# Moving operands at odd multiples of 32 bytes, and a feed-forward loop written out

**Trace summary.** One profiled execution on the slowest core, in us unless ns is written; L12 is line 12 of the kernel. 1 busy time (PEld: TensorE's weight loads), 2 busy tenths in 40 slices (PEclk: granted clock), 3 DMA queues, 4 the chain that ended last, 5 costly groups with the idle time before them and its releaser, 6 DMA issues. The chain is left out here.

```text
span 2763.8 us, 51119 instructions
## 1 busy us (share of the span) xinstructions
PE 2683.0 (97%) x21116; PEld 2587.0 (94%) x21116; DVE 1899.2 (69%) x2409; ACT 1178.4 (43%) x1228; POOL 0.2 (0%) x4
## 2 busy tenths in 40 slices
PE   7999999998999999999999999999899999999998
PEld 7989999998999999999999899859899999999998
DVE  7778877886888788888872236756666665656566
ACT  4666554434543444343432233333444443434343
POOL 0000000000000000000000000000000000000000
PEclk9999999999999999999999999999999999999999
DMA  7666666675888888878743253404455554545453
GB/s 281 223 226 220 212 232 237 237 244 191 268 269 278 274 280 273 279 274 275 272 171 100 99 166 126 154 20 145 146 192 189 184 192 160 186 166 185 167 184 106
DMA packets 282686, 558.37 MB, mean 202 GB/s; under 512 B 10408, under 2 KB 16841, under 8 KB 282057
## 3 DMA queue, kind: packets, MB, share of 16 engines
q1 hardware_dynamic: 282104, 553.60, 58.5%
q10 hardware_dynamic: 400, 2.11, 0.3%
HBM read 553.57 MB, written 2.10 MB: 201 GB/s over the span
## 5 line engine op out<-in xcount | busy, mean ns | idle before, releaser
L882 DVE TENSOR_TENSOR WL<-RAW,WH 128x1024 fp32r<-128x1024 f32 x840 | 1018.9, 1223 | 699.8 <-ACT WH L477 692.1
L477 ACT ACTIVATE WH<-RAW 128x1024 fp32r<-128x1024 f32 x840 | 890.9, 1063 | 1404.1 <-PE PS L1591 1280.2
L1589 PE MATMUL PS<-XH,WH 128*128 128x256 f32 x4288 | 1215.9, 284 | 41.1 <-issue 27.5
L1590 PE MATMUL PS<-XL,WH 128*128 128x256 f32 x4288 | 1205.6, 281 | 0.0
L1591 PE MATMUL PS<-XH,WL 128*128 128x256 f32 x4288 | 1204.9, 281 | 0.0
L1589 PEld LDWEIGHTS PS<-XH,WH 128*128 128x128 f32 x4288 | 815.2, 190 | 46.9 <-issue 33.3
L1590 PEld LDWEIGHTS PS<-XL,WH 128*128 128x128 f32 x4288 | 815.6, 190 | 1.2 <-issue 0.7
L1591 PEld LDWEIGHTS PS<-XH,WL 128*128 128x128 f32 x4288 | 815.0, 190 | 0.0
L1589 PE MATMUL PS<-HH,WH 128*128 128x256 f32 x1728 | 482.8, 279 | 0.4 <-DVE X L1192 0.4
L1590 PE MATMUL PS<-HL,WH 128*128 128x256 f32 x1728 | 482.3, 279 | 0.0
L1591 PE MATMUL PS<-HH,WL 128*128 128x256 f32 x1728 | 482.2, 279 | 0.0
(11 more groups left out here) (240 smaller groups left out, 1888.2 us busy)
## 6 DMA issues: line engine op xcount, KB each, us to landing
RAW<-in_w_ff SPq DMA_DIRECT2D x128, 1024.0 KB, 5.4
RAW<-in_w_in SPq DMA_DIRECT2D x112, 1024.0 KB, 5.1
RAW<-in_w_up SPq DMA_DIRECT2D x88, 1024.0 KB, 4.8
adab<-in_ada_w SPq DMA_DIRECT2D x128, 512.0 KB, 4.7
RAW<-in_w_down SPq DMA_DIRECT2D x44, 1024.0 KB, 5.0
ada1b<-in_ada_w SPq DMA_DIRECT2D x64, 512.0 KB, 5.9
RAW<-in_w_out SPq DMA_DIRECT2D x32, 1024.0 KB, 5.0
RAW<-in_w_oa SPq DMA_DIRECT2D x8, 1024.0 KB, 5.1
```

The source lines that it names most:

```text
L477: A(WH[:, c.base % 2, hs], RAW[:, c.base % SLOTS, hs], ACT.Copy).then_inc(hi_done, 1)
L882: tt(WL[:, b, hs], RAW[:, c.base % SLOTS, hs], WH[:, b, hs].bitcast(f32), ALU.subtract)\
L1589: MM(out[:, f, :], wh, xh, start=first and f % 2 == 0, stop=False, skip_group_check=True)
L1590: MM(out[:, f, :], wh, xl, start=False, stop=False, skip_group_check=True)
```

**Old kernel.**

- time, median of 3: 2763.87 us (2761.56 to 2767.94)
- the profiled execution, its own time: 2765.6 us
- its span: 2763.8 us
- mean granted TensorE clock: 0.983
- PE busy: 2683.0 us (97%), 21116 matmuls
- PEld busy: 2587.0 us (94%)
- DVE busy: 1899.2 us (69%)
- ACT busy: 1178.4 us (43%)
- HBM read: 553.57 MB, 201 GB/s over the span

**Task.**

```python
def conv_gated_mlp(h, w_up, conv_w, conv_b, w_down):      # w_up 2048 x 11264, w_down 5632 x 2048
    gate, up = jnp.split(h @ w_up, 2, axis=-1)
    return (jax.nn.gelu(dwconv_centred(gate, conv_w, conv_b), approximate=True) * up) @ w_down

def second_block(x, ...):
    ...
    x = x + g1 * (y @ w_out[l])
    x = x + g2 * conv_gated_mlp(modulate(rmsnorm(x, norm2_g[l]), sh2, sc2), *ffn)
    return rmsnorm(x, final_norm_g)
```

**Modification.** The base of all offsets is 16512 bytes, a multiple of 64. WH and WL already lie at an odd multiple of 32 bytes. The change moves XH, XL, HH, HL, NT and the tiles that share their room from +64 to +96, and the constants and the arena behind them by 64 bytes. In the second feed-forward part the loop is replaced by its eight steps, written out on SyncE, ScalarE, VectorE and TensorE. The loop of the first feed-forward part stays.

```diff
-FF2_ITERS = (STEPS2 - 3) // 2
...
         WH = at("WH", [P, 2, FT, NB], 32 * K + 32, f32r)
         WL = at("WL", [P, 2, FT, NB], 48 * K + 32, f32r)
         X = at("X", [P, KC, T], 64 * K + 64)
-        XH = at("XH", [P, KC, T], 80 * K + 64, f32r)
-        XL = at("XL", [P, KC, T], 96 * K + 64, f32r)
-        HH = at("HH", [P, 2, FT, T], 112 * K + 64, f32r)
-        HL = at("HL", [P, 2, FT, T], 120 * K + 64, f32r)
-        NT = at("NT", [P, KC, T], 112 * K + 64)
-        CON = 128 * K + 64
+        XH = at("XH", [P, KC, T], 80 * K + 96, f32r)
+        XL = at("XL", [P, KC, T], 96 * K + 96, f32r)
+        HH = at("HH", [P, 2, FT, T], 112 * K + 96, f32r)
+        HL = at("HL", [P, 2, FT, T], 120 * K + 96, f32r)
+        NT = at("NT", [P, KC, T], 112 * K + 96)
+        CON = 128 * K + 128
...
-        t1 = 112 * K + 64
+        t1 = 112 * K + 96
...
@@ SyncE; the same edit on ScalarE (act), VectorE (dve) and TensorE (pe)
             ff2_step(Place(0))
             ff2_step(Place(1))
-            with sp.Fori(0, FF2_ITERS) as i:
-                ff2_step(Place(2, i, 2))
-                ff2_step(Place(3, i, 2))
+            for j in range(2, STEPS2 - 1):
+                ff2_step(Place(j))
```

More of the change, by code:

```diff
@@ L246, in build_program @@
         SM = at("SM", [P, KC, T], AR + 8 * K)
-        fcl = at("fcl", [P, TT, 2 * T], 80 * K + 64)
-        fcd = at("fcd", [P, 2, P], 84 * K + 64)
-        fU = at("fU", [P, FNG, 2 * T], 88 * K + 64)
+        fcl = at("fcl", [P, TT, 2 * T], 80 * K + 96)
+        fcd = at("fcd", [P, 2, P], 84 * K + 96)
+        fU = at("fU", [P, FNG, 2 * T], 88 * K + 96)
         KS = at("KS", [P, 2, 5, HW], AR + 24 * K)
@@ L252, in build_program @@
         YS = at("YS", [P, 4, HW], AR + 48 * K)
[L253 to L258, removed]
+        hSD = at("hSD", [P, 2, 2, TT, HW], 80 * K + 96)
+        dec = at("dec", [P, 2, TT, HW], 96 * K + 96)
+        Ef = at("Ef", [P, TT, 6 * P], 104 * K + 96)
+        pz = at("pz", [33, T], 110 * K + 96)
+        w1h = at("w1h", [33, 64], 111 * K + 96)
+        w2h = at("w2h", [64, 64], 111 * K + 96 + 512)
         w3h = at("w3h", [64, 2048], t1)
@@ L861, in _ @@
             ff2_step(Place(1))
-            with act.Fori(0, FF2_ITERS) as i:
-                ff2_step(Place(2, i, 2))
-                ff2_step(Place(3, i, 2))
+            for j in range(2, STEPS2 - 1):
+                ff2_step(Place(j))
             for s in range(4):
@@ L1550, in _ @@
             ff2_step(Place(1))
-            with dve.Fori(0, FF2_ITERS) as i:
-                ff2_step(Place(2, i, 2))
-                ff2_step(Place(3, i, 2))
+            for j in range(2, STEPS2 - 1):
+                ff2_step(Place(j))
             c, q = Place(C_END - 4), Place(Q_END - 4)
@@ L1999, in _ @@
             ff2_step(Place(1))
-            with pe.Fori(0, FF2_ITERS) as i:
-                ff2_step(Place(2, i, 2))
-                ff2_step(Place(3, i, 2))
+            for j in range(2, STEPS2 - 1):
+                ff2_step(Place(j))
             for s in range(SLOTS):
```

**Estimate beforehand.** TensorE issuing 256-column matmuls back to back was taken to bound the kernel almost everywhere. From 2764 us, 31 for the loop's jumps and 53 for the pace came off, giving 2680 us, range 2667 to 2742.

**Outcome.** Change in run time: -0.41%.

| | before | after |
|---|---|---|
| time, median | 2767.69 us (11 runs) | 2753.03 us (11 runs) |
| ratio after / before, 95% interval | | 0.9959 (0.9948 to 0.9969) |
| span of the profiled execution | 2763.8 us | 2750.6 us |
| granted clock, mean | 0.983 | 0.990 |

By the ratio the change is 0.41% faster, about 11 us (the two medians lie 14.7 us apart), where 84 us were forecast.

A forecast was written before the change was run, and what follows sets the result against it.

The forecast's parts named there:

- the loop: Second feed-forward loop, written out: three jumps back lose about 10.2 us each, 31 us in all, all on the path.
- the pace: Matmuls moving XH, XL, HH or HL: 116.7 to CH's 113.3 ns, 61 us on 18,048, 53 taken; given the larger chance.
- new gaps: Second feed-forward part: none expected in the written-out code, since the same steps before the loop run straight without a gap.
- the case of MH's slow pace for XH and HH: Moved tiles everywhere at MH's pace, 1.3 ns more per matmul: 2757 us; no chance of its own given.

**Why the prediction was right about the loop and wrong about the pace.**

**Main cause of the measured outcome.** The change is the sum of a gain and a loss. The second feed-forward loop written out, with nothing moved, makes the kernel faster by 1.34% (2728.5 us against 2765.4); the new places, with the loop kept, make it slower by 0.72% (2782.5 us). Together they measured 0.41% faster, 2753.0 us against 2767.7, which is the sum of the two within their intervals. In the second feed-forward part, the same 6337 matmuls in every trace, it is 770.8 us before, 741.5 with the loop written out alone (-29.3) and 748.1 with both (+6.6). Taken in the other order it is 774.2 with the new places alone (+3.4) and then -26.1.

**The loop: right.** The prediction took 10.2 us for each of the three jumps back, 31 us, from turns of 144.9 and 144.4 us against 134.4 at the straight pace. 29.3 us were measured, and 26.1 at the new places. In the trace of before TensorE stands twice at each jump, 4.1 to 4.3 us and then 1.4 to 2.1 us, 17.7 us in all; the rest is the stretch at the 1.2 GHz level behind it. In the chain of waits, ScalarE's and VectorE's conversion of a chunk (1.06 and 1.24 us) stands inside the longer gap of the first jump. The prediction also expected the written-out code to run without new gaps, as the steps in front of the loop do; it did, at a granted clock of 1.00 over the whole part. The Trainium skill, "Runtime: NRT & Kernel Launch", section "Instruction fetch mechanics", says that a taken branch to instructions not at hand makes the engine wait for their fetch. The trace of before agrees with that reading in that the gaps of this part stood at the jumps only and were named "issue". That the fetch is what fills them, no run here shows.

**The pace: wrong, and this is the step that failed.** Call a moving tile's offset less that of the weight tile, modulo 128 bytes, its distance. The prediction gave XH and HH, the activations of most matmuls, the 113.3 ns that CH (the context activations) ran at before, because they would then stand at the same distance: 53 us of gain. They took 117.8 ns instead of 116.7. On 18,048 matmuls, of which some 1,400 ran at 117.8 ns already, that is a loss of about 18 us; the whole kernel with the new places alone, MH and CH included, was 17 us slower (20 by the ratio). The distance does set which paces occur, but it does not fix one:

- With every matmul tile at distance 0 from the weights the pace was 120.0 ns throughout, at even multiples of 32 bytes; MH and CH in the changed kernel, at odd ones, ran at 120.0 ns too.
- At distance 32 it was 116.7 ns for about nine in ten matmuls and 117.8 for nearly all others, with moving tiles at even multiples (before) and at odd ones (the kernel with odd moving tiles at distance 32 ran its part in 741.1 us).
- At distance 64 there are two paces, 113.3 and 117.8 ns.

The trace of before had shown both for distance 64, in CH and in MH (the merged activations) alike; the failed inference was to take CH's 113.3 ns as the more likely one.

**What picks one of the two.** The pace changes where the moving tile changes or behind a break (an idle moment of TensorE, or other matmuls in between), and holds elsewhere. In the kernel before, CH ran at 113.3 ns the five times that it came behind XH at 116.7 ns without a break, one chunk each; behind a break it ran once at 113.3 (two chunks) and once at 117.8. After the change XH and HH have distance 64. From 121 us on they stay at 117.8 ns, through some 60 breaks. With HH at distance 64, and XH in front of it left at its old place and at 116.7 ns, HH ran at 113.3 ns 23 times of 25, from the same bytes at which it ran at 117.8 in the changed kernel; that was worth 7.4 us of the part (734.1 against 741.5). So the stream ahead is part of the cause. That it is not the whole is shown by the other two of the 25, and by MH in the kernel before, which went from 118.0 to 113.3 ns in the middle of its stage, behind a break. With nothing moved and the loop behind it written out, the same MH did so some 57 us earlier. What a break does to the pace stays open. So does one difference between the tiles: modulo 256 bytes CH and MH stood at distance 192 before, XH and HH stand at 64 now, and no kernel put XH and HH at 192 or MH and CH at 64. Behind a break, MH and CH at 192 took 113.3 ns about every other time, XH and HH at 64 nearly never.

**A cost that was overlooked.** MH and CH were treated as untouched since they lie at odd multiples before and after. The arena moved by 64 bytes while the weights did not, so their distance went from 64 to 0 and their pace to 120.0 ns. On 1,152 matmuls that is about 5 us.

**The range.** The prediction named the case of MH's slow pace for XH and HH, at 2757 us with the loop's gain, but closed its range at 2742. The measured 2753 us is that case. Two paces for the new distance were in the trace, one better and one worse than the present one, and the range left out the worse.

The Trainium skill, "TensorE: Matmul & The Clock Gate", section "Step-by-step: what each phase is for", says that loading the next weights does not take read bandwidth from the running matmul. The runs show that at the full clock the pace goes from 113.3 to 120.0 ns with the place of the weights against the moving tile. Whether the weight load's reads are what does it, no run here shows.

**What to carry to other kernels.**

Where matmuls with fresh weights stream back to back, measure the pace, start to start, for each tile that moves, and set it beside its distance from the weight tile modulo 128 bytes; here every tile at distance 0 cost 61 us more than XH and HH at 32 and MH and CH at 64, of 2730. Before trusting the best pace seen at a distance, look whether the same distance shows another one, and what ran in front of either; and when one group of tiles is moved, recompute the distance of every other group. Test a place and a loop apart: here the loss hid half of the gain.

**What the hardware did that was not expected.**

- The pace takes few fixed values, 113.3, 116.7, 117.8 and 120.0 ns for 256 columns, holds one until the moving tile changes or a break comes, for up to hundreds of microseconds, and does not follow the load on the DMA: in the kernel before XH ran at 116.7 ns in the first feed-forward part at 275 GB/s as in the second at 188.
- At the 1.2 GHz level the place made no difference: matmuls start every 213.3 ns in the kernel before, in the changed one and with all tiles at distance 0. So the penalty showed only at 2.4 GHz.
- With the weights as the 512 columns that move and XH stationary, distance 0 was the better one: there most of them ran at 226.7 ns, in the other kernels most at 233.3. The timeline of TensorE in the kernel before gives 15 matmuls in 3.50 us, 233.3 ns each, and the one with all tiles at distance 0 gives 18 in 4.08 us, 226.7 ns:

```profile
205.25 0.40 PE L1600 MATMUL PS<-WH,XH 128*128 128x512 f32 x1
...
208.75 0.40 PE L1600 MATMUL PS<-WH,XH 128*128 128x512 f32 x1
```
```profile
204.63 0.39 PE L1596 MATMUL PS<-WH,XH 128*128 128x512 f32 x1
...
208.71 0.39 PE L1596 MATMUL PS<-WH,XH 128*128 128x512 f32 x1
```
